# Banks taken at TensorE's turn, and sample pieces spread over the conv products of the last mixer

## What was changed

- A product asks with its reads alone and takes its bank when TensorE is given to it (`take`); before, `hold` took the bank first and the ask came after. The scheduler refuses such an ask while fewer than two banks are open.
- Small products of the mixer carry `room`, the number of banks that must be open before TensorE is given to them; before, they took the best bank without a wait in the model.
- In the per-layer embedding the projection takes its bank after the gate product and after the gate's operations are queued.
- In the last pass the sample states come ahead of conv chunks 1 to 3 in the ring's order, with 1,536 words of scratch there. The spread value rows and the kept key rows go to the scratch and no longer to the tile's input. Only these five blocks are pinned and the ring passes around them. Conv chunks 1 to 3 run beside the attention chunks, with up to two sample pieces after each conv product.
- The spread of the next group comes after the products of this one. At the end of stream B one square goes to VectorE, with a Ln of one column queued ahead of it.

```diff
+LEADS = 2
+SCRATCH = 1536
+BESIDE = 2
...
-        def hold():
-            while 6 - len(held) < 2:
-                yield None
+        def take(reads, hot=False):
+            yield (list(reads), [], hot, 1, True)
             return nb(True)
...
+            if smp:
+                o += [(sg_d, 0, k * 1024, (k + 1) * 1024) for k in range(4)] + [(None, 0, 0, SCRATCH)]
             for c in range(1, 4):
                 o += halves(wca_d, c) + [(wcb_d, c, 0, 1024)]
-            if smp:
-                o += [(sg_d, 0, k * 1024, (k + 1) * 1024) for k in range(4)]
             for m2 in range(4):
                 o += halves(wo_d, m2)
             return o
@@ -616,20 +618,29 @@
...
+            kept = [k for s in streams for k in s.pins if k < freed]
             while wst["issued"] < len(order):
                 i = wst["issued"]
-                if i - freed >= NWS or (limit is not None and i >= limit):
+                if i - min(kept + [freed]) >= NWS or (limit is not None and i >= limit):
                     return
                 d, blk, w0, w1 = order[i]
                 words = w1 - w0
                 lo = wst["pos"]
-                if lo + words > RW:
-                    lo = 0
+                moved = True
+                while moved:
+                    moved = False
+                    if lo + words > RW:
+                        lo, moved = 0, True
+                    for k in kept:
+                        if place[k][0] < lo + words and lo < place[k][1]:
+                            lo, moved = place[k][1], True
                 if any(place[k][0] < lo + words and lo < place[k][1] for k in range(freed, i)):
                     return
                 place.append((lo, lo + words))
                 wst["pos"] = lo + words
                 wst["issued"] += 1
+                if d is None:
+                    continue
...
-            S.rel = S.wi if S.pin is None else min(S.wi, S.pin)
+            S.rel = S.wi
             pump()
...
-        def pe(reads, writes=(), hot=False):
-            return (list(reads), list(writes), hot)
+        def pe(reads, writes=(), hot=False, room=0):
+            return (list(reads), list(writes), hot, room, False)
...
-        def unit(S, w, n, lo, bank, hold=True):
-            yield pe([xall(S, n), w.all], [bank.v(0, n)])
-            mm(bank.v(0, n), [(w(lo + k * 128, lo + (k + 1) * 128), xv(S, k, n)) for k in range(8)])
+        def unit(S, w, n):
+            b = yield from take([xall(S, n), w.all])
+            mm(b.v(0, n), [(w(k * 128, (k + 1) * 128), xv(S, k, n)) for k in range(8)])
+            return b
...
+                yield pe([W.v(o["kz"], o["kz"] + n)], room=1)
                 bk = nb()
...
-            last_pass = T.idx >= len(tiles) - 2
             sg = None
-            if last_pass:
-                for c in range(1, 4):
-                    yield from conv_chunk(S, T, c)
-                if ns:
-                    S.pin = S.wi
+            if T.idx >= len(tiles) - 2:
                 sgs = []
                 for k in range(4):
                     w = yield from get(S, sg_d, 0, k * 1024)
                     sgs.append(w)
-                    release(S)
+                    if ns:
+                        S.pins.append(w.index)
+                w = yield from get(S, None, 0)
                 if ns:
-                    sg = sample_gla(S, T, sgs, kz_build)
-            done_c = 4 if last_pass else 1
+                    S.pins.append(w.index)
+                release(S)
+                if ns:
+                    sg = sample_gla(S, T, sgs, w.base, kz_build)
...
-                yield pe([wv_(S, T, "kt", 0, 2 * n), wv_(S, T, "qtz", 0, 4 * n)])
+                yield pe([wv_(S, T, "kt", 0, 2 * n), wv_(S, T, "qtz", 0, 4 * n)], room=2)
                 ams[s] = step_a(s)
 
             if ns:
-                for _ in range(FIRST):
-                    go = yield from piece()
+                go = yield from piece()
             while T.idx > 0 and not gla_done[T.idx - 1]:
                 yield None
+            done_c = 1
             for s in range(nch):
                 yield from prep(s)
                 if prev is not None:
+                    yield pe([prev[2].v(512, 1024)], room=1)
                     step_d(*prev)
                 if done_c < 4:
-                    yield from conv_chunk(S, T, done_c)
+                    for k in range(3):
+                        yield from conv_unit(S, T, done_c, k)
+                        for _ in range(BESIDE):
+                            if go:
+                                go = yield from piece()
                     done_c += 1
-                for _ in range(EACH):
-                    if go:
-                        go = yield from piece()
                 kb, k0 = kz_at(s)
-                yield pe([ams[s], kb.v(k0, k0 + 512), Sr[gk["k"] % 2].v(0, 256)])
+                yield pe([ams[s], kb.v(k0, k0 + 512), Sr[gk["k"] % 2].v(0, 256)], room=2)
                 bo, oq = step_c(s, ams[s])
                 prev = (s, bo, oq)
...
-        def sample_gla(S, T, sgs, kz_build):
+        def sample_gla(S, T, sgs, base, kz_build):
             n, npr = T.n, T.npr
             W, o = S.W, T.o
+            yield pe([wv_(S, T, "kt", 0, 2 * n)], room=1)
             kz_build(npr, n)
-            kept = S.xn.v(2048, 2560, 0, NS, r=True)
+            kept = WR.v(base + 1024, base + 1536, 0, NS, r=True)
             act(kept, W.v(o["kz"], o["kz"] + 512, 0, NS), AF.Copy)
             bo = S.sb
             G = 2
@@ -1234,8 +1249,8 @@
 
             def spread(g):
                 for b in range(G):
-                    lo = (g % 2) * 1024 + b * 512
-                    act(S.xn.v(lo, lo + 512, 0, NS, r=True), vts.v(0, 512, 0, NS), AF.Copy, scale=cst.v(C_ID + g * G + b, C_ID + g * G + b + 1, 0, NS))
+                    lo = base + b * 512
+                    act(WR.v(lo, lo + 512, 0, NS, r=True), vts.v(0, 512, 0, NS), AF.Copy, scale=cst.v(C_ID + g * G + b, C_ID + g * G + b + 1, 0, NS))
 
             def decay(g, pp):
                 lo = (g % 4) * 256
@@ -1249,24 +1264,23 @@
             spread(0)
             for g in range(ng):
                 yield "unit"
-                if g + 1 < ng:
-                    spread(g + 1)
                 new = []
                 for pp in range(2):
                     sg, sn = decay(g, pp)
-                    bk = yield from hold()
-                    base = (g % 2) * 1024
+                    at = base
                     prs = []
                     for hh in range(2):
                         hd = 2 * pp + hh
-                        rv = S.xn.t[0:NS, base:base + 512 * G].bitcast(F32R).rearrange("p (a b) -> p a b", a=G)[:, :, hd * 128:(hd + 1) * 128]
-                        prs.append((S.xn.v(2048 + pp * 256 + hh * 128, 2048 + pp * 256 + (hh + 1) * 128, 0, NS, r=True),
-                                    Ref(S.xn.name, base, base + 512 * G, rv)))
-                    yield pe([S.xn.v(base, base + 512 * G)], [bk.v(0, 256)])
+                        rv = WR.t[0:NS, at:at + 512 * G].bitcast(F32R).rearrange("p (a b) -> p a b", a=G)[:, :, hd * 128:(hd + 1) * 128]
+                        prs.append((WR.v(base + 1024 + pp * 256 + hh * 128, base + 1024 + pp * 256 + (hh + 1) * 128, 0, NS, r=True),
+                                    Ref(WR.name, at, at + 512 * G, rv)))
+                    bk = yield from take([WR.v(at, at + 512 * G)])
                     mm(bk.v(0, 256), prs)
                     tt(sg, sn, bk.v(0, 256), ALU.add)
                     drop(bk)
                     new.append((sg, sn))
+                if g + 1 < ng:
+                    spread(g + 1)
...
             t2 = gla_norm(bo, 64, oq)
+            S.pins = []
+            pump()
...
-                    bp_ = yield from hold()
                 else:
-                    bg_ = yield from hold()
-                    bp_ = yield from hold()
-                    yield from unit(S, ws[q], n, 0, bg_)
-                flush(S, n, pend, seen, 8, 2)
-                if N is not None:
-                    xprep(m)
-                yield pe([wp_.all, wv_(S, T, "p", 0, 2 * n)], [bp_.v(0, n)])
-                mm(bp_.v(0, n), [(wp_((q * 2 + k) * 128, (q * 2 + k + 1) * 128), wv_(S, T, "p", k * n, (k + 1) * n)) for k in range(2)])
-                if q == 1:
-                    release(S)
-
+                    bg_ = yield from unit(S, ws[q], n)
                 t = tgate(S, n)
 
                 def gate(bg_=bg_, t=t):
                     tt(t, bg_.v(0, n), S.rs.v(0, n), ALU.mult)
                     act(t, t, AF.Tanh, scale=0.5)
                     drop(bg_)
+
+                later(gate)
+                flush(S, n, pend, seen, 8, 2)
+                if N is not None:
+                    xprep(m)
+                bp_ = yield from take([wp_.all, wv_(S, T, "p", 0, 2 * n)])
```

(79 more changed lines are left out.)

## The program it belongs to

```python
h = x + 0.5 * rms_norm(swiglu(rms_norm(x, ng[0]), f1_gate, f1_up, f1_down), ng[1])
mix, s_new, conv_new = token_mixer(rms_norm(h, ng[2]), s0, conv0, w_in, ...)
h = h + rms_norm(mix, ng[3])
h = h + 0.5 * rms_norm(swiglu(rms_norm(h, ng[4]), f2_gate, f2_up, f2_down), ng[5])
gate = sigmoid(rms_norm(h, ng[6]) @ w_ple_gate)
h = h + rms_norm((p @ w_ple_proj) * gate, ng[7])
# token_mixer: gated linear attention (4 heads, dk 64, dv 128), per token
#   S_t = diag(a_t) S_(t-1) + k_t^T v_t ; o_t = q_t S_t
# beside a short gated convolution of 3 taps on 512 channels: B * conv3(C * h)
# sample tokens start from a state of their own and make one step each
```

## Baseline

| what | value |
|---|---|
| time, median of 3 runs | 1616.84 us (1616.22 to 1619.04) |
| the profiled execution | 1618.81 us, span of its slowest core 1617.3 us |
| spans of the 8 cores | 1605.1 to 1617.3 us |
| TensorE busy | 1520.7 us, 94% |
| VectorE, ScalarE, GpSimd busy | 731.6, 720.7, 268.5 us |
| granted clock, mean of the slowest core | 0.973 |
| chain that ended last | TensorE 80%, DMA 7%, VectorE 5%, ScalarE 4% |
| filler products | 102 |

### Its profile

One profiled execution on the slowest core, in us unless ns is written; L12 is line 12 of the kernel. 1 busy time (PEld: TensorE's weight loads), 2 busy tenths in 40 slices (PEclk: granted clock), 3 DMA queues, 4 the chain that ended last, 5 costly groups with the idle time before them and its releaser, 6 DMA issues.

```text
span 1617.3 us, 28059 instructions; the slowest of 8 cores (1605.1 to 1617.3 us)
## 1 busy us (share of the span) xinstructions
PE 1520.7 (94%) x9411; PEld 1477.4 (91%) x9411; DVE 731.6 (45%) x1433; ACT 720.7 (45%) x1427; POOL 268.5 (17%) x512
## 2 busy tenths in 40 slices
PE   6999989899998999999899999899998989999996
PEld 5999989899997999988899999899988988989985
DVE  3441356644326843055654413774225664433146
ACT  4112573751148512285573125831247356411266
POOL 3211111121121221111112113121111110111110
PEclk9999989999999999999999999999999996999998
DMA  8965834378567896564357658698664443565661
GB/s 248 297 186 166 235 114 135 94 221 246 182 187 234 245 312 199 159 183 151 110 158 236 196 179 250 183 296 256 197 172 153 145 146 95 179 182 179 195 180 71
DMA packets 83454, 305.40 MB, mean 189 GB/s; under 512 B 9538, under 2 KB 12498, under 8 KB 82548
## 3 DMA queue, kind: packets, MB, share of 16 engines
q0 software_dynamic: 73040, 283.97, 59.2%
q1 hardware_dynamic: 10276, 19.65, 3.7%
HBM read 292.83 MB, written 10.75 MB: 188 GB/s over the span
## 4 chain that ended last, share of the span: by engine, by line
PE 80%; DMA 7%; DVE 5%; ACT 4%; issue 3%; SPq 0%; DVEq 0%; ACTq 0%; POOLq 0%
PE ps_bank L485 79%; DMA sb_wring<-f1b 2%; DMA sb_wring<-f2a 2%; ACT L535 1%; DMA sb_wring<-f2b 1%; DVE sb_hB L539 1%; ACT sb_xnB L535 1%; PE ps_bank L509 1%; DMA sb_hB<-x 1%; DVE sb_xnB L539 1%; ACT sb_ta L535 0%; PE ps_bank L517 0%; ACT sb_WA L535 0%; DVE sb_tb L544 0%; DMA sb_wring<-wpg 0%
## 5 line engine op out<-in xcount | busy, mean ns | idle before, releaser
L485 PE MATMUL ps_bank<-sb_xnA,sb_wring 128*128 128x344 f32 x2208 | 399.5, 325 | 23.1 <-DVE sb_WA L544 7.0
L485 PE MATMUL ps_bank<-sb_xnB,sb_wring 128*128 128x344 f32 x2208 | 395.4, 323 | 6.6 <-ACT sb_xnB L535 4.7
L485 PEld LDWEIGHTS ps_bank<-sb_xnA,sb_wring 128*128 128x128 f32 x2208 | 360.4, 192 | 32.6 <-issue 32.0
L485 PEld LDWEIGHTS ps_bank<-sb_xnB,sb_wring 128*128 128x128 f32 x2208 | 357.3, 190 | 13.3 <-issue 12.6
L485 PE MATMUL ps_bank<-sb_WA,sb_wring 128*128 128x344 f32 x1872 | 330.7, 322 | 8.3 <-DMA sb_wring<-f1b 5.2
L485 PE MATMUL ps_bank<-sb_WB,sb_wring 128*128 128x344 f32 (+1 forms) x1904 | 334.0, 320 | 1.0 <-DVE sb_wring L539 0.6
L485 PEld LDWEIGHTS ps_bank<-sb_WA,sb_wring 128*128 128x128 f32 x1872 | 302.0, 189 | 13.1 <-issue 12.8
L485 PEld LDWEIGHTS ps_bank<-sb_WB,sb_wring 128*128 128x128 f32 x1904 | 308.4, 190 | 2.7 <-issue 2.6
L635 POOL DMA_DIRECT2D sb_wring<-f2a x132 | 69.7, 528 | 354.3 <-PE ps_bank L485 292.2
L635 POOL DMA_DIRECT2D sb_wring<-f1a x132 | 69.9, 538 | 274.5 <-PE ps_bank L485 258.4
L535 ACT ACTIVATE sb_tg0A<-sb_tg0A 128x344 f32<-128x344 f32 x78 | 38.2, 489 | 171.9 <-DVE sb_tg0A L539 171.8
(11 more groups left out here) (201 smaller groups left out, 1650.3 us busy)
## 6 DMA issues: line engine op xcount, KB each, us to landing
sb_wring<-f1a POOLq DMA_DIRECT2D x132, 512.0 KB, 7.9
sb_wring<-f2a POOLq DMA_DIRECT2D x132, 512.0 KB, 5.9
sb_wring<-f1b POOLq DMA_DIRECT2D x48, 704.0 KB, 5.3
sb_wring<-f2b POOLq DMA_DIRECT2D x48, 704.0 KB, 5.3
sb_wring<-wca POOLq DMA_DIRECT2D x24, 512.0 KB, 5.5
sb_wring<-wo POOLq DMA_DIRECT2D x24, 512.0 KB, 4.8
sb_wring<-wpg POOLq DMA_DIRECT2D x24, 512.0 KB, 9.0
sb_wring<-wg POOLq DMA_DIRECT2D x12, 512.0 KB, 6.6
```

The source lines that it names most:

```text
L485: ins = e.matmul(out.ap, a.ap, b.ap, start=(first and i == 0), stop=(last and i == n_ - 1))
```

## Forecast, written ahead of the run

The prediction took TensorE, busy for 94% of the span, to bound the kernel. From 1616.8 us it took 12 us for the last mixer and 2 us for the banks: 1603 us, range 1594 to 1614.

## On the chip

New time over old: 0.9912, so faster.

The changed kernel took 1606.4 us (median of 6 runs, 1602.55 to 1611.31) against 1618.5 us for the kernel before beside it, a ratio of 0.9912 with a 95% interval of 0.9886 to 0.9937 (the two medians alone give 0.9925, which lies within it). That is 12 us less, and 1603 us had been predicted.

What follows compares the result with a forecast made beforehand.

Steps and rivals of the forecast that it cites:

- The new bank waits are worth 2 us: Everywhere outside the last mixer: bank part given 2 us; TensorE's largest wait a bank could cause taken as 9.5 us.
- The spread of the sample pieces brings 12 us in the last mixer: Last mixer with sample tokens: dense products replace most fillers and much low clock, about 12 us back.
- The estimate of 28 us to be won: Last mixer, 1310 to 1370 us: 16.5 us of full-clock time lost plus 11.1 us of fillers.
- The small ring holds both streams back: Conv products of B wait behind sample pieces, small ring holds A: 10 us more fillers at half clock, 1626 us; slower 0.09.
- The end is bound by VectorE and gains 0 to 1 us: Kernel end: VectorE runs A's last sums until 1607.1 us, B's scale is there at 1605.5; earlier Ln table wins 0 to 1 us.

## Review

### Why the time was predicted well and its parts were not

The main cause of the 12 us is the bank part of the change: a product no longer holds a PSUM bank while it waits for its turn, its data or its weights, and the small groups of the mixer ask before they take one. In the first two mixers of stream B this took the stretch from 131.2 to 122.0 us and from 129.4 to 122.0 us. With the sample arrangement of before put back, so that only the embedding's new order and the last square on VectorE stand beside the bank part, the kernel took 1601.5 us, against 1610.3 us for the changed kernel and 1621.5 us for the kernel before on the same chip. The bank part thus gives more than the whole gain, and the spread of the sample pieces takes some of it away.

Inside the bank part the later taking weighs most in these two mixers. With the early bank put back into the changed kernel they took 129.0 and 128.1 us; with the bank counts of the small groups ignored instead they stayed at 122.1 and 121.7 us; on the kernel before, the later bank alone gave 125.2 and 125.4 us and the asks and counts alone 128.0 and 128.5 us. The embedding's new order, which came with the later bank, is not behind it: it is also in the kernel with the early bank put back. For the whole kernel the split is not as clear: the counts alone gave a ratio of 0.9921, nearly that of the changed kernel (0.9912), because they shortened the last mixer.

In the kernel before, the waiting product of each stream held one of the six banks. The small groups, whose asks did not look at banks, were put into TensorE's queue before the last reader of their bank was done, and TensorE stood idle for 4.5 and 2.2 us. With the asks and counts alone these two stalls are gone, but 31 fillers stand in mixer 1 where 8 were: the scheduler then found nothing else that it could run. The granted clock of mixer 1 was 0.94 with the stalls, and 0.99 in the changed kernel.

- **"The new bank waits are worth 2 us": this step failed.** They were worth 9.2 + 7.4 = 16.6 us in the two mixers. The forecast took an entry of 9.5 us in 13 pieces, for a square of ScalarE, for the largest wait that a bank could cause; that one is a wait for data. The list of the same core has a larger one, and another of the same kind (total us, times, longest us):

```profile
PE ps_bank L485 <- DVE sb_WB L539: 11.0, 4, 4.5
PE ps_bank L485 <- DVE sb_tg1B L539: 7.0, 4, 2.4
```

The first is for the last step of a conv chunk, a multiplication (4.5 and 4.4 us in mixers 1 and 2, 1.3 us in the last), the second for the step that frees a gate product's bank (2.2 to 2.4 us, once in every mixer). These are few and long waits, and what ends them reads a bank and doesn't write the product's inputs. And a stall was priced at its idle time alone; idle fell by 6.6 us in mixer 1 and the busy time by 3.0 us more, at a higher clock.
- **"The spread of the sample pieces brings 12 us in the last mixer": this step failed too, in its sign.** The last mixer took 155.8 us before and after. The changed kernel with the sample arrangement of before was 8.8 us faster (1601.5 against 1610.3 us on one chip). The symptoms had been read rightly: low clock and fillers. The cure was not one: across the kernel before and the changed one the clock of that mixer rose from 0.87 to 0.93, but its fillers went from 37 to 63 (11.2 to 13.0 us of TensorE) and its idle time from 11.0 to 13.4 us. The estimate of 28 us to be won also counted the low clock over the fillers, whose own time was already in it. Moreover the bank part had already shortened that mixer (148.4 us with the old arrangement), so the spread was measured against a stretch that no longer had all the stalls of before.
- **"The small ring holds both streams back": the forecast named this as its counter-case, and it happened in part.** Beside each other on one chip, TensorE waited 4.2 us for blocks of the ring in the last mixer, where it waited for none without the spread, and 4.3 us for ScalarE at A's last boundary, against 0.8 us. With the spread A's last mixer takes 151 us (115 us with the old arrangement, 126 us in the kernel before) and ends 31 us before B's, not 57 us, so less work of B's mixer is left beside A's boundary. 4.2 + 3.5 us = 7.7 us is the size of the difference in idle time (13.0 against 5.4 us). That these two waits are the reason is read from the traces; no run took one of them away.
- **"The end is bound by VectorE and gains 0 to 1 us": right.** The embedding and the end took 45.2 and 45.3 us.
- **The sum was right because errors cancelled**: 14.6 us too little for the banks in the first two mixers, and 12 us put on the last mixer, which kept its length (its ffn2 gained 2.9 us). 16.6 + 2.9 = 19.5 us is also what the median core gained in the profiled execution, the fastest of the changed kernel's six; the slowest core, which is the metric, showed 12 us over all of them. Where both kernels ran often on one chip, the median core gained 14.3 us (1614.0 to 1599.7) and the slowest 11.2 us. So the good total was luck.

Two points stay open. The bank counts alone, on the kernel before, shortened the last mixer from 155.8 to 141.8 us, more than any other kernel did; which of its stalls they removed was not isolated, and why less of that is there when both parts are combined (148.4 us) was not either. And the kernel with the later bank alone has only two times (1604.2 and 1611.4 us), so how much of the total is its own rests on the lengths of its mixers.

### What to carry to other kernels

In a list of waits, sort by the longest single wait and by who released it: where what ends the wait only reads a bank, the product waited for the bank, and what helped here was to take the bank later. A buffer that is taken before its user can run is lost to all others, and a scheduler that merely avoids the shortage turns the stalls into fillers (from 8 to 31 in a mixer here, 128 us long and not 131). And a change made of several parts has to be timed part by part: here one part gave and another took 8.8 us away.

### What had not been expected of the hardware

A few stalls of 2 to 4.5 us went with a granted clock of 0.94 over a mixer of 130 us. The clock was not low over all of it: it fell to its lower level right after each of the two stalls. Stretches of 6 us of mixer 1 on core 4 of the kernel before, around the stall of 2.2 us and around that of 4.5 us (columns as in the stretches above):

```profile
211.46:217.46 6.00, 3.65 (x25) 3.22 (x23) 2.25 (x6) 4.22 (x9) 1.06 (x2) 0.96 0.78 223
217.46:223.46 6.00, 5.80 (x23) 5.47 (x24) 1.59 (x8) 3.94 (x9) 0.00 (x0) 0.50 0.16 57
289.46:295.46 6.00, 1.73 (x14) 1.59 (x12) 5.26 (x9) 3.88 (x10) 0.90 (x2) 1.00 0.87 257
295.46:301.46 6.00, 5.76 (x23) 5.66 (x24) 4.23 (x8) 4.17 (x8) 0.00 (x0) 0.51 0.00 1
```

In the 6 us behind each stall the granted clock was 0.50 and 0.51, the 1.2 GHz level, and TensorE, though busy, got 23 instructions done; the stretches at 1.00 without a wait in them had 38 to 48. Each of the 8 cores has the two stalls, and on each the mean clock of the 6 us behind them was 0.50 or 0.72, worked out from the clock records. Behind waits of 0.97, 0.5 and 0.5 us in the same mixer of core 4 the clock stayed at 1.00. In mixer 1 of the changed kernel only the first two such stretches, right behind the boundary, were below 1.00 (0.90 and 0.81 on core 3).

The stretch in which the first of the stalls lies, from B's boundary on, on core 5 of the kernel before:

```profile
201.90:225.00 23.10, 18.36 (x95) 16.08 (x94) 14.39 (x29) 18.89 (x36) 2.11 (x4) 0.83 0.30 95
```

And of the changed kernel:

```profile
198.70:225.00 26.30, 24.37 (x152) 22.04 (x151) 17.44 (x35) 23.04 (x50) 4.22 (x8) 0.94 0.39 118
```

TensorE was idle for 4.7 us in the first and for 1.9 us in the second, and its clock was 0.83 and 0.94. The price of such a stall was thus clearly more than its idle time: mixer 1 became 9.6 us shorter for 6.6 us less idle time, with 12 more instructions run. An estimate from the rows of mixer 1: clock lost was 131.68 x 0.06 = 7.9 us before and 122.04 x 0.01 = 1.2 us after, so 6.7 us came back by the clock and 6.6 us by the idle time, and 2.3 us of that went into 11 more fillers, which leaves 11 us against the 9.6 us measured.
